# Block levels of a gated linear attention as 64x64 tile pairs, with the short rows of each head in their own 32 partitions

## What was changed

The prompt tokens of a head are split into two halves of 64. The first level gives the pairs across the halves, one 64x64 product; every other level gives two 64x64 products (one per half) into the two partition halves of a bank. The masks shrink to 64 columns and select into a packed matrix AD, which ScalarE spreads into the diagonal blocks of AT at the end. The score matrix, values and keys of the 16 sample and 2 halo rows of head h lie in partitions 32h to 32h+17, so that products of four heads go to or come from four different partition groups. A new step multiplies the main queries with the halo keys (hm) and puts the result beside the sample scores, GpSimd scales the main queries by the halo's decay, and the output product of main columns then reads the state ahead of the halo, as the halo columns do, in one product of 130 columns. An output tile takes four products in place of five. The state products of the main block and the sample are interleaved around the first norm.

```diff
@@ -400,6 +407,7 @@
         extra_at(27, "ksT")
+        extra_at(28, "hm")
         extra_at(31, "Shalo")
...
@@ -433,10 +441,12 @@
         for j in range(KT):
             chunk("wo", NWO + j, j)
             step("lnsum", 0, j)
-        step("Smain")
+        step("Ss", 0)
+        step("Sm", 0)
         for p in range(KT // 2):
             step("lnc", 0, p)
-        step("Ssamp")
+        step("Ss", 1)
+        step("Sm", 1)
         for c in range(NC_FF):
             for a in range(2):
...
@@ -760,14 +770,17 @@
                 else:
                     a, c = kbO, qbO
                 o = take(pe, "lv", l)
+                first, second = slice(MA.start, MA.start + HB), slice(MA.start + HB, W)
+                pairs = ((first, second),) if l == 0 else ((first, first), (second, second))
                 for h in range(H_B):
-                    ins = mm(o[:, h * P:(h + 1) * P], a[:, h, MA], c[:, h, MA], start=True, stop=True)
+                    for i, (keys, queries) in enumerate(pairs):
+                        ins = mm(o[i * HB:(i + 1) * HB, h * HB:(h + 1) * HB], a[:, h, keys], c[:, h, queries], start=True, stop=True)
                 ins.then_inc(filled("lv", l), 1)
                 if l >= 3:
                     o = take(pe, "lvs", l)
                     n = DEC_T if l < 6 else SH
                     for h in range(H_B):
-                        ins = mm(o[0:n, h * SH:h * SH + n], a[:, h, 0:n], c[:, h, 0:n], start=True, stop=True)
+                        ins = mm(o[32 * h:32 * h + n, 0:n], a[:, h, 0:n], c[:, h, 0:n], start=True, stop=True)
                     ins.then_inc(filled("lvs", l), 1)
 
             def v_turn(g):
@@ -778,51 +791,78 @@
                 ins.then_inc(filled("vT", g), 1)
 
             def v_turn_small():
-                for g in range(2):
-                    o = take(pe, "vTs", g)
-                    for c in range(4):
-                        ins = tr(o[0:SH, c * P:(c + 1) * P], vbT[:, 4 * g + c, 0:SH], ident)
-                    ins.then_inc(filled("vTs", g), 1)
+                o = take(pe, "vTs")
+                for i in range(2):
+                    for h in range(H_B):
+                        ins = mm(o[32 * h:32 * h + SH, i * P:(i + 1) * P], vbT[:, 2 * h + i, 0:SH], ident, start=True, stop=True)
+                ins.then_inc(filled("vTs"), 1)
 
             def ks_turn():
                 pe.wait_ge(s_gq, 2)
-                for name, cols, rows in (("ksM", MA, P), ("ksS", slice(0, SH), SH)):
-                    o = take(pe, name)
-                    for h in range(H_B):
-                        ins = tr(o[0:rows, h * P:(h + 1) * P], ks[:, h, cols], ident)
-                    ins.then_inc(filled(name), 1)
-
-            def state(name, k, val, rows):
+                o = take(pe, "ksM")
+                for h in range(H_B):
+                    ins = tr(o[:, h * P:(h + 1) * P], ks[:, h, MA], ident)
+                ins.then_inc(filled("ksM"), 1)
+                o = take(pe, "ksS")
+                for h in range(H_B):
+                    ins = mm(o[32 * h:32 * h + SH, 0:P], ks[:, h, 0:SH], ident, start=True, stop=True)
+                ins.then_inc(filled("ksS"), 1)
+
+            def state_halo():
+                read(pe, "vTs")
+                read(pe, "ksS")
+                for h in range(H_B):
+                    r = slice(32 * h, 32 * h + SH)
+                    mm(take(pe, "Sh", h)[:, 0:DV], ksH[r], vSH[r].rearrange("p a c -> p (a c)"), start=True, stop=True).then_inc(filled("Sh", h), 1)
+
+            def state_main(g):
+                for i in range(2):
+                    read(pe, "vT", i)
+                read(pe, "ksM")
+                o = take(pe, "Sm", g)
+                for i in range(2):
+                    h = 2 * g + i
+                    ins = mm(o[:, i * DV:(i + 1) * DV], ksM[:, h, :], vM[:, 2 * h:2 * h + 2, :].rearrange("p a c -> p (a c)"), start=True, stop=True)
+                ins.then_inc(filled("Sm", g), 1)
+
+            def state_sample(i):
+
+                if i:
+                    pe.wait_ge(s_half, 2)
                 for g in range(2):
-                    for turned in ("vT", "vTs"):
-                        read(pe, turned, g)
-                for turned in ("ksM", "ksS"):
-                    read(pe, turned)
-                for g in range(2):
-                    o = take(pe, name, g)
-                    for i in range(2):
-                        h = 2 * g + i
-                        ins = mm(o[:, i * DV:(i + 1) * DV], k[0:rows, h, :],
-                                 val[0:rows, 2 * h:2 * h + 2, :].rearrange("p a c -> p (a c)"), start=True, stop=True)
-                    ins.then_inc(filled(name, g), 1)
+                    o = take(pe, "Ss", g) if i == 0 else ps[:, turn[("Ss", g)][0], :]
+                    h = 2 * g + i
+                    r = slice(32 * h, 32 * h + DEC_T)
+                    ins = mm(o[:, i * DV:(i + 1) * DV], ksS[r], vSH[r].rearrange("p a c -> p (a c)"), start=True, stop=True)
+                    ins.then_inc(filled("Ss", g) if i else s_half, 1)
+
+            def halo_level():
+
+                pe.wait_ge(s_gq, 2)
+                o = take(pe, "hm")
+                for h in range(H_B):
+                    ins = mm(o[32 * h:32 * h + SH, 0:P], ks[:, h, 0:SH], qs[:, h, MA], start=True, stop=True)
+                ins.then_inc(filled("hm"), 1)
 
             def gla_out(h):
                 if h == 0:
                     read(pe, "lv", 7)
                     read(pe, "lvs", 7)
-                    for g in range(2):
-                        read(pe, "Sh", g)
+                    pe.wait_ge(s_at, 2)
+                    read(pe, "hm")
+                    pe.wait_ge(s_qh, H_B)
+                    for c in range(KT):
+                        read(pe, "S", c)
                     pe.wait_ge(s_s0, 16)
                     pe.wait_ge(s_gq, 2)
                 o = take(pe, "O", h)
                 for i in range(2):
                     c = 2 * h + i
                     a = o[:, i * W:(i + 1) * W]
-                    mm(a[:, 0:SH], vSH[0:SH, c, :], ASH[0:SH, h, :], start=True, stop=False)
-                    for S, cols in ((s0t, SA), (S_p, HA)):
-                        mm(a[:, cols], S[:, h, i * P:(i + 1) * P], qs[:, h, cols], start=False, stop=(cols is HA))
-                    mm(a[:, MA], vM[:, c, :], AT[:, h, :], start=True, stop=False)
-                    ins = mm(a[:, MA], S_lo[:, h, i * P:(i + 1) * P], qs[:, h, MA], start=False, stop=True)
+                    mm(a, vSH[32 * h:32 * h + SH, i, :], ASH[32 * h:32 * h + SH], start=True, stop=False)
+                    mm(a[:, DEC_T:W], S_p[:, h, i * P:(i + 1) * P], qs[:, h, DEC_T:W], start=False, stop=False)
+                    mm(a[:, SA], s0t[:, h, i * P:(i + 1) * P], qs[:, h, SA], start=False, stop=False)
+                    ins = mm(a[:, MA], vM[:, c, :], AT[:, h, :], start=False, stop=True)
                 ins.then_inc(filled("O", h), 1)
 
             def rms_sums():
...
+                    read(act, "lv", 7)
+                    for i in range(2):
+                        r = slice(i * HB, (i + 1) * HB)
+                        copy(AT[r, :, r], AD[r]).then_inc(s_at, 1)
                 elif s == "vT":
                     copy(vM[:, 4 * a[0]:4 * a[0] + 4, :], product(act, "vT", a[0]).rearrange("p (a c) -> p a c", c=P)).then_inc(drained("vT", a[0]), 1)
                 elif s == "vTs":
-                    for g in range(2):
-                        copy(vSH[0:SH, 4 * g:4 * g + 4, :], product(act, "vTs", g)[0:SH].rearrange("p (a c) -> p a c", c=P)).then_inc(drained("vTs", g), 1)
+                    copy(vSH, product(act, "vTs")[:, 0:DV].rearrange("p (a c) -> p a c", c=P)).then_inc(drained("vTs"), 1)
                 elif s == "ksT":
                     copy(ksM, product(act, "ksM").rearrange("p (a c) -> p a c", c=P)).then_inc(drained("ksM"), 1)
 
-                    o = product(act, "ksS")[0:SH].rearrange("p (a c) -> p a c", c=P)
-                    copy(ksS[0:SH], o)
-                    act.activation(ksH[0:SH], o, ACT.Identity, scale=const(C_HALO, 1, SH)).then_inc(drained("ksS"), 1)
+                    o = product(act, "ksS")[:, 0:P]
+                    copy(ksS, o)
+                    act.activation(ksH, o, ACT.Identity, scale=const(C_HALO, 1)).then_inc(drained("ksS"), 1)
                 elif s == "O":
...
                     dve.wait_ge(s_at0, 1)
-                mask = const(C_LEV + l * P, P) if l < 7 else ident
-                mask = mask.bitcast(U32).rearrange("p (a t) -> p a t", a=1).to_broadcast([P, H_B, P])
-                o = product(dve, "lv", l)
+                o = product(dve, "lv", l)[:, 0:H_B * HB].rearrange("p (a t) -> p a t", a=H_B)
                 if l:
                     read(dve, "lv", l - 1)
-                dve.copy_predicated(AT, mask, o.rearrange("p (a t) -> p a t", a=H_B)).then_inc(drained("lv", l), 1)
```

(95 more changed lines are left out.)

## What the kernel has to compute

```python
def gla_block(S, inp):
    q, k, v, la = inp
    L = q.shape[2]
    b = jnp.cumsum(la, axis=2)
    tri = jnp.tril(jnp.ones((L, L), dtype=bool))
    diff = b[:, :, :, None, :] - b[:, :, None, :, :]
    decay = jnp.exp(jnp.where(tri[:, :, None], diff, -jnp.inf))
    a = jnp.einsum('bhtc,bhtsc,bhsc->bhts', q, decay, k)
    o = jnp.einsum('bhts,bhsv->bhtv', a, v) + jnp.einsum('bhtc,bhcv->bhtv', q * jnp.exp(b), S)
    b_last = b[:, :, -1:, :]
    S_new = jnp.exp(b_last[:, :, 0, :])[..., None] * S + jnp.einsum('bhsc,bhsv->bhcv', k * jnp.exp(b_last - b), v)
    return S_new, o

def gla_mixer(q, k, v, la, S0):
    B, T, H, _ = q.shape
    L = min(CHUNK, T)
    n = T // L

    def to_blocks(a):
        return a.astype(jnp.float32).reshape(B, n, L, H, a.shape[-1]).transpose(1, 0, 3, 2, 4)

    S_fin, o = lax.scan(gla_block, S0.astype(jnp.float32), (to_blocks(q), to_blocks(k), to_blocks(v), to_blocks(la)))
    o = o.transpose(1, 0, 3, 2, 4).reshape(B, T, H, v.shape[-1])
    return o, S_fin
```

## The kernel as it stood

| what | value |
|---|---|
| time, median of 3 runs | 575.57 us (573.77 to 575.66) |
| profiled execution's own time | 573.88 us |
| span of its slowest core (of its fastest) | 571.7 us (567.2 us) |
| PE busy | 555.7 us, 97% of the span, 4123 instructions |
| DVE, ACT, POOL busy | 249.6 us, 197.0 us, 47.5 us |
| chain of waits, by engine | PE 91%, DVE 4%, DMA 3%, ACT 1% |
| granted TensorE clock, by core | 0.988 to 0.992 |
| mask copy of a level on DVE (128x512 elements) | 8 times, 5.9 us, 731 ns each |
| longest waits of PE | DVE 2.3 us and 1.5 us in the first stages, DVE 1.8 us ahead of one level (L764) |

### One profiled run, no edit

How to read it: one execution, slowest core, us unless ns; L and a number is a source line. 1 busy time by engine, 2 the same in 40 slices (tenths; PEclk the granted TensorE clock), 3 DMA queues, 4 the chain that set the end, 5 groups by cost and what they waited for, 6 DMA issues and landing times.

```text
span 571.7 us, 10109 instructions; the slowest of 8 cores (567.2 to 571.7 us)
## 1 busy us (share of the span) xinstructions
PE 555.7 (97%) x4123; PEld 531.0 (93%) x4123; DVE 249.6 (44%) x610; ACT 197.0 (34%) x396; POOL 47.5 (8%) x140
## 2 busy tenths in 40 slices
PE   7999999999998999999899999999999999999994
PEld 5989999999997888999899999999999999999993
DVE  3612524350026366554652512521786566600366
ACT  4444468851157353423332433100600000000255
POOL 0000000000001002000000000001133333300001
PEclk9999999999999899999898999999999999999998
DMA  8951111211145223553643444778488998887751
GB/s 244 305 177 38 37 38 39 73 38 38 38 146 163 66 70 91 156 167 110 187 146 117 161 129 143 242 263 263 152 268 254 293 290 282 255 279 265 246 172 42
DMA packets 26301, 92.65 MB, mean 162 GB/s; under 512 B 2936, under 2 KB 3848, under 8 KB 26128
## 3 DMA queue, kind: packets, MB, share of 16 engines
q1 hardware_dynamic: 26256, 92.01, 50.7%
HBM read 89.66 MB, written 2.34 MB: 161 GB/s over the span
## 4 chain that ended last, share of the span: by engine, by line
PE 91%; DVE 4%; DMA 3%; ACT 1%; issue 0%; SPq 0%; ACTq 0%; DVEq 0%
PE ps L553 37%; PE ps L540 11%; PE ps L541 10%; PE ps L542 10%; PE ps L921 8%; PE ps L684 2%; DMA sb<-wts 1%; PE ps L721 1%; PE ps L764 1%; DMA x_raw_raw<-xall 1%; PE ps L698 1%; PE ps L805 1%; PE ps L823 1%; PE ps L647 1%; PE ps L561 1%; PE ps L752 1%
## 5 line engine op out<-in xcount | busy, mean ns | idle before, releaser
L553 PE MATMUL ps<-sb 128*128 128x146 f32 (+1 forms) x1824 | 239.0, 290 | 0.2 <-DMA sb<-wts 0.2
L553 PEld LDWEIGHTS ps<-sb 128*128 128x128 f32 x1824 | 233.3, 191 | 1.9 <-issue 0.7
L1032 ACT ACTIVATE sb<-ps 128x146 f32<-128x146 f32 (+5 forms) x135 | 48.3, 385 | 153.8 <-PE ps L542 86.0
L540 PE MATMUL ps<-xp_hi_r,ring_hi_r 128*128 128x348 f32 (+1 forms) x288 | 93.7, 326 | 1.5 <-DVE xp_lo_r L1291 1.3
L541 PE MATMUL ps<-xp_lo_r,ring_hi_r 128*128 128x348 f32 (+1 forms) x288 | 92.7, 322 | 0.0
L542 PE MATMUL ps<-xp_hi_r,ring_lo_r 128*128 128x348 f32 (+1 forms) x288 | 92.7, 322 | 0.0
L1288 DVE SCALAR_TENSOR_TENSOR sb<-sb 128x146 f32<-128x146 f32 (+2 forms) x178 | 59.8, 390 | 42.4 <-ACT sb L1038 39.4
L540 PEld LDWEIGHTS ps<-xp_hi_r,ring_hi_r 128*128 128x128 f32 x288 | 54.3, 188 | 4.2 <-DVE xp_lo_r L1291 3.1
L541 PEld LDWEIGHTS ps<-xp_lo_r,ring_hi_r 128*128 128x128 f32 x288 | 54.4, 189 | 0.1
L542 PEld LDWEIGHTS ps<-xp_hi_r,ring_lo_r 128*128 128x128 f32 x288 | 54.3, 188 | 0.0
L921 PE MATMUL ps<-sb 128*128 128x146 f32 x352 | 44.0, 287 | 0.0
(11 more groups left out here) (183 smaller groups left out, 554.7 us busy)
## 6 DMA issues: line engine op xcount, KB each, us to landing
sb<-wts SPq DMA_DIRECT2D x146, 512.0 KB, 4.7
x_raw_raw<-xall SPq DMA_DIRECT2D x8, 521.0 KB, 11.2
sb<-xnat SPq DMA_DIRECT2D x8, 448.0 KB, 3.5
sb<-params SPq DMA_DIRECT2D x1, 1597.5 KB, 20.6
sb<-wts SPq DMA_DIRECT2D x4, 256.0 KB, 8.5
sb<-xown SPq DMA_DIRECT2D x1, 584.0 KB, 22.7
o_y<-sb SPq DMA_DIRECT2D x4, 146.0 KB
sb<-ck SPq DMA_DIRECT2D x1, 512.0 KB, 7.3
```

The costliest lines, as they stand in the source:

```text
L540: mm(out, w, x, start=first, stop=False)
L553: ins = mm(out, w[:, k0 + k, :], x[:, k, :], start=(k == 0), stop=(k == nk - 1))
L1032: return act.activation(out, in_, ACT.Copy, scale=scale)
```

## Measured

New time over old: 0.9895, so faster.

The changed kernel takes 569.41 us (median; lowest 568.68) where the kernel before takes 575.62 us. The ratio is 0.9895 with a 95% interval of 0.9871 to 0.9918, so 4.7 to 7.4 us faster. The 575.62 us are the 575.57 us from above with a fourth execution added. The experiments' medians and all ratios are of executions in which no die ran at a lowered clock throughout; the 569.41 us are the median of four executions, one of which did (645.18 us), and without it the median is 569.32 us.

What follows compares the result with a forecast made beforehand. PE, busy 97% of the span, was taken as the bound. Terms -2.5 - 1.3 - 1.3 + 0.1 - 0.0 = -5.0 us gave 570.6 us, stated as 571.0, within 567.0 and 575.5 us.

Steps and rivals of the forecast that it cites:

- The output products, -2.5 us: GLA output tiles: four products in place of five, a tile from 1.41 to 1.10 us, eight tiles give -2.5 us.
- The levels, -1.3 us: GLA levels: 64 instructions taking 8.5 us become 120 narrow ones at an estimated 60 ns, 7.2 us: -1.3 us.
- The strongest way to the other side: Levels: narrow products don't overlap, 120 at 133 ns cost +7.5 us, time 580.6 us; slower by over 0.5%: chance 0.08.
- The states, -1.3 us: Halo and sample states: four partition groups overlap, 4.0 to 2.0 us; half fill PE's first-norm wait, so -1.3 us.
- The small steps, -0.3 and +0.4 us: Value turns save about 0.3 us; the new halo scores add eight instructions, +0.4 us.
- The waits, -0.6 and +0.6 us: PE's 1.8 us wait ahead of a level shrinks by 0.6; first output product waits for two ScalarE copies, +0.6 us.

## Afterwards

### Why the prediction was right, and which of its terms were mis-sized

The main cause of the gain is that small products of the GLA overlap on TensorE when neighbours in its stream lie in different partition groups. Two parts carry most of it: the levels, whose products alternate between the two halves of the output partitions (2.0 us), and the halo and sample states, whose heads are read from a 32-partition group each (1.8 us against the kernel before). With the levels as whole 128x128 products again the work of TensorE from the first level to the first norm ("the stretches" here, on cores whose clock fell equally often) took 120.7 us against 118.7; with the same narrow products in an order that doesn't alternate it also took 120.7; with all heads' states read from one group it took 120.8. The kernel before took 123.8. The scores of the sample and halo rows, which now go to four groups too, fell by another 0.7 us; no run changed them alone.

**What bounds the kernel.** The prediction took TensorE as the bound, so that the time follows its cost in the changed steps. This held: the stretches of TensorE's stream shrank by 5.1 us and the mean span of the cores by 4.7 to 4.8 us.

**The output products, -2.5 us: the step that failed.** The prediction put a tile at 1.10 us with eight instructions after 1.41 us with ten: it priced the pair of instructions that goes at 0.31 us, and counted nothing for the products that stay and become wider. The tile came to 1.30 us, and the eight tiles fell by 0.8 us. The pair that went was a cheap one: the last two 128-column pairs took 0.30 + 0.32 us, and the one that is left takes 0.40, which saves 0.22. And merging the columns made the 18-row pair longer (146 columns for 18: 0.44 us for 0.32), which gave back 0.12. With the five products of before put back, and the halo scores gone, the whole stretch was only 0.6 us longer than in the changed kernel. What keeps a tile of the changed kernel dear is the 18-row pair between products of 128 rows. With that product spread over all 128 partitions (which mixes the heads' rows, so the output is wrong) and nothing else changed, a tile took 0.92 us, the stretches 115.6 us and the kernel 565.5 us instead of 569.4. The Trainium skill, "TensorEngine Tiling (Array Packing)", section "Tiling Modes", says that changing the tiling mode, not just the tile, drains TensorE. The traces here agree: the 128-row product behind the 18-row one takes 0.32 us next to it and 0.22 us where the row count stays the same.

**The levels, -1.3 us.** The prediction estimated 60 ns per narrow instruction, where a wide one took 133. The pitch was 49 ns, 46 at full clock, and the term measured -2.0 us after 0.8 us were lost in the products beside the levels, most of it in the weight chunks. The mechanism was the one foreseen, alternating partition halves. The strongest way to the other side that it named, narrow products that don't overlap and cost 133 ns each, didn't happen; even without alternation they took 62 ns.

**The states, -1.3 us.** The prediction halved them, to 2.0 us, and gave away part of that to the wait at the first norm. They fell to 0.7 + 1.4 us, which is about that 2.0. The term measured -1.8 us: 1.3 at the halo states and 0.5 at the norm. There was no wait left over for the shorter states: PE stands idle at the norm for 0.15 us in the kernel before and for the same 0.15 us in the changed one. What cost something was the new order: the main states, 128 rows each, now stand between the 16-row ones, and their busy time rose from 1.9 to 2.3 us. Lines of the kernel before, for the sample and the main states:

```profile
L805 PE MATMUL ps<-sb 16*128 16x256 f32 x8 | 2.0, 387 | 0.0
L805 PE MATMUL ps<-sb 128*128 128x256 f32 x8 | 1.9, 384 | 0.0
```

With one group for all heads, in that same order, the kernel lost 2.1 us against the changed one, 0.9 of it at the norm, so there it took 0.4 us more than the kernel before.

**The small steps, -0.3 and +0.4 us.** The prediction had the turns of the values cheaper and the products of the main queries with the halo keys new. The halo scores cost 0.33 us more, and the value turn takes 0.56 us instead of 0.87, as forecast. The score products of the sample and halo rows, which it left out, fell from 1.8 to 1.2 us of busy time, and from 1.5 to 0.7 us from start to start.

**The waits, -0.6 and +0.6 us.** The prediction had the shorter mask copies shorten PE's 1.8 us wait ahead of a level, and two new ScalarE copies hold up the first output product. Neither came. The wait stands ahead of the first level, and what ends it is the DVE product that scales that level's operands; no mask copy precedes it, so shorter mask copies couldn't reach it. The two ScalarE copies take 414 ns each and were done before the 2.2 us chunk that hides them ended: the time from the last level to the first output product went from 2.7 to 2.5 us.

The sum was -5.0 us and the measured change -6.2 us; the stretches give -5.1. That the sum came so near is luck: the output term was 1.7 us too large, the level and state terms were 0.7 and 0.5 us too small, and 0.7 us came from the sample-row scores that it left out. The other 1 us isn't in these steps. The time is that of the slowest core, which lay 2.5 us above the mean of the eight before (eleven executions) and 1.9 us after (three); what causes that isn't shown, and the rest is within the interval of the ratio.

### What to carry to other kernels

Products narrower or shorter than 128 paid here by overlap, so order them so that neighbours lie in different partition groups; the same 64-column products in the wrong order gave back all that the levels had gained. A product with few rows between products of 128 rows cost twice here, by a slower product (0.44 us for 0.25) and by 0.1 us on each neighbour: look at the time of the neighbours, and try whether the short product can span all partitions without taking in what isn't its own, or whether the short ones can stand together. The run that spread it shows what there is to gain (3.1 us of the stretches), not yet a kernel that gets it. When a tile's cost is predicted from the number of its instructions, take the price of each instruction from its place in the timeline, not from a mean.

### What the runs showed of the hardware that was not expected

An 18-row product of 146 columns took 0.44 us for its two instructions, from its start to that of the next, and the same product over 128 rows 0.25 us, between the same neighbours. More rows were faster. How much of the 0.44 us is the product and how much a switch at its end can't be told apart here.

Eight narrow instructions in one partition half took 0.61 us (the first level), and sixteen that alternate between two halves 0.62 us. Sixteen of which eight go to one half and then eight to the other took 0.89 us.

TensorE's granted clock fell from its upper level of 2.4 GHz to the lower of 1.2 GHz in short episodes, each worth 1.6 us, and their number differed between cores that run the same program. Windows of core 0 and of core 1 of the changed kernel (busy us and count of PE, PEld, DVE, ACT, POOL; granted clock; DMA share; GB/s):

```profile
300.00:305.00 5.00, 5.00 (x48) 4.58 (x36) 2.77 (x11) 1.07 (x3) 3.10 (x4) 1.00 0.58 197
305.00:310.00 5.00, 5.00 (x38) 4.62 (x38) 0.45 (x2) 0.29 (x1) 0.00 (x0) 0.67 0.05 16
310.00:315.00 5.00, 5.00 (x51) 4.38 (x48) 3.91 (x14) 3.18 (x5) 0.00 (x0) 0.99 0.56 186
```

```profile
280.00:285.00 5.00, 5.00 (x36) 4.78 (x38) 1.08 (x3) 0.93 (x2) 0.00 (x0) 0.66 0.41 138
...
305.00:310.00 5.00, 5.00 (x30) 4.63 (x30) 1.41 (x6) 0.29 (x1) 1.06 (x2) 0.79 0.33 108
310.00:315.00 5.00, 5.00 (x41) 4.56 (x41) 1.05 (x4) 0.29 (x1) 0.00 (x0) 0.53 0.16 23
```

Core 0 has one episode, behind the sample's value products of 32 columns (302.3 to 305.8 us in its timeline); core 1 has one more at 280 us, behind the 1.8 us in which PE waits ahead of the first level, and a longer one in the later place. That is 3.2 us between two cores that do the same work (118.7 and 121.9 us in the stretches above), more than any single part of the change was worth. Why one core has more of them than another was not tried.
